# Four modulation slabs split by k tiles between two engines, and the order of work around the first features

## The diff under test

The second half of each of the first four slabs (of the fourth slab, only its last two k tiles) goes to TensorE: the weights themselves are the stationary operand, the column of the condition moves, and the sums land in columns 0 to 15 of bank 2. VectorE keeps the rest of each slab (18 steps instead of 32), and its partial sums are reduced into columns 16 to 31; one more addition joins the two. Block 5, 7 and 9 wait for TensorE's products instead of VectorE's steps, and the counts move accordingly (`ada_steps`). The first weight loads wait for 12 steps, the end of slab 2's first half. The turned vectors move from bank 7 to bank 3, and the turn of the rows waits no longer for their copy. On VectorE the mean stands ahead of slab 0, the rows' scaling behind it, and no conversion stands ahead of the modulation vector; `P_SMALL`'s conversion stands inside the features. On ScalarE the features come ahead of the first conversions of `P_IN1`.

```diff
@@ -322,6 +322,10 @@
 
         return (ada_start_landed[n % 4], 16 * (n // 4 + 1)) if n < 8 else (ada_landed[n % 2], 16 * ((n - 8) // 2 + 1))
 
+    def ada_steps(slab):
+
+        return 4 * slab if slab < 4 else 18 + 8 * (slab - 4)
+
     STEPS = [(h, t) for h in range(HEADS) for t in range(TT)]
 
     block = nc.Block()
...
@@ -363,7 +367,7 @@
                 dst = dst.rearrange("p (k n) -> p k n", k=4)
             sp.dma_start(dst, src).then_inc(raw_landed[b % RAW], 16)
 
-        sp.wait_ge(ada_step, 16)
+        sp.wait_ge(ada_step, ada_steps(3))
         load(0, w2["w_in"].rearrange("(k p) n -> p k n", p=P)[:, :, C_KI:C_U], "small")
         for s, c in enumerate(IN1_COLS):
             for j in range(2):
...
@@ -442,10 +446,12 @@
 
         def ada_block(n):
 
-            if 4 <= n < 10:
-                pool.wait_ge(ada_step, 4 * (n - 3))
+            if 4 <= n < 10 and n % 2:
+                pool.wait_ge(sem["ada_products"], (n - 3) // 2)
+            elif 4 <= n < 10:
+                pool.wait_ge(ada_step, ada_steps(n // 2 - 1))
             elif n >= 10:
-                pool.wait_ge(ada_step, 4 * (n - 1))
+                pool.wait_ge(ada_step, ada_steps(4) + 4 * (n - 9))
             pool.dma_start(ada_buffer(n).rearrange("p (k n) -> p k n", k=4),
                            slab_src(w2["w_ada"], 4 * (n % 2), (n // 2) * W)).then_inc(ada_signal(n)[0], 16)
...
@@ -566,21 +572,37 @@
                 last.then_inc(done, 1)
 
 
+        def ada_product(slab, k0):
+
+            n = 2 * slab + 1
+            pe.wait_ge(*ada_signal(n))
+            for j in range(4):
+                for k in range(k0, 8):
+                    w = ada_buffer(n)[:, (k - 4) * W + j * P:(k - 4) * W + (j + 1) * P]
+                    last = pe.matmul(bank[2][:, 4 * slab + j:4 * slab + j + 1], w, stat[:, 8 + k:9 + k],
+                                     start=(k == k0), stop=(k == 7))
+            last.then_inc(sem["ada_products"], 1)
+
         pe.wait_ge(sem["const_landed"], 16)
+        pe.wait_ge(sem["c_act"], 1)
+        ada_product(0, 4)
+        ada_product(1, 4)
         pe.wait_ge(small_landed, 16 * 12)
-        pe.transpose(bank[7][:, 0:V_ROWS], vec_rows[0:V_ROWS, :], ident[0:V_ROWS, 0:V_ROWS])
+        pe.transpose(bank[3][:, 0:V_ROWS], vec_rows[0:V_ROWS, :], ident[0:V_ROWS, 0:V_ROWS])
         for g in range(CG):
-            last = pe.transpose(bank[7][:, P + g * TAPS:P + (g + 1) * TAPS], tap_rows[:, g * P:(g + 1) * P],
+            last = pe.transpose(bank[3][:, P + g * TAPS:P + (g + 1) * TAPS], tap_rows[:, g * P:(g + 1) * P],
                                 ident[0:TAPS, 0:TAPS])
         last.then_inc(sem["vec_turned"], 1)
-        pe.wait_ge(sem["vec_copied"], 2)
         turn(N_H1, xs_z)
+        ada_product(2, 4)
+        ada_product(3, 6)
         for s in range(4):
-            pe.wait_ge(ada_step, 8 * (s + 1))
+            pe.wait_ge(ada_step, ada_steps(s + 1))
             for j in range(4):
-                last = pe.matmul(bank[2][:, 4 * s + j:4 * s + j + 1], ada_acc[:, s, j * P:(j + 1) * P], ones[:, 0:1],
+                last = pe.matmul(bank[2][:, 16 + 4 * s + j:17 + 4 * s + j], ada_acc[:, s, j * P:(j + 1) * P], ones[:, 0:1],
                                  start=True, stop=True)
         last.then_inc(sem["ada_reduced"], 1)
+        pe.wait_ge(sem["vec_copied"], 2)
         pe.wait_ge(sem["mod_copied"], 1)
 
         pe.wait_ge(lo_ready, P_SMALL + 1)
...
@@ -1095,14 +1115,14 @@
         sumsq(N_H1, x, xs_z)
         rows1(N_H1, x, xs_z)
         conv(P_SMALL)
-        conv(P_IN1, 3)
         act.wait_ge(sem["gains"], 1)
         features(N_H1, f_z, gain1, modT[:, 0:8])
-        conv(P_IN1 + 3)
+        conv(P_IN1, 3)
         for t in range(TT):
             act.wait_ge(*((piece_used, P_SMALL + 1) if t else (acc_done, U_SMALL + 1)))
             act.activation(z[:, t, C_KI:C_U], bank[2 * (U_SMALL % 2) + t][:, 0:SMALL], ACT.Copy)\
                 .then_inc(acc_free[t], 1)
+        conv(P_IN1 + 3)
 
         def slab_out(p, u, c, func, i=0, pair=None, scaled=False):
...
@@ -1465,12 +1485,12 @@
                         last = dve.tensor_scalar(f[:, kt, :], ps, gain[:, kt:kt + 1], shift[:, kt:kt + 1],
                                                  ALU.mult, ALU.add)
                 last.then_inc(nt["feat_dve"], 1)
+            if between is not None:
+                conv(between)
             for g in range(4):
                 dve.wait_ge(nt["hi"], 4 * fi + g + 1)
                 ks = slice(2 * g, 2 * g + 2)
                 dve.tensor_tensor(a_lo[:, ks, :], f[:, ks, :], a_hi[:, ks, :], ALU.subtract).then_inc(nt["lo"], 1)
-                if between is not None:
-                    conv(between + g)
 
         def features_x(n, gain):
...
@@ -1501,35 +1521,35 @@
                 if k == 0:
                     o = dve.tensor_scalar(slot, w, c, None, ALU.mult)
                 else:
-                    dve.wait_ge(ada_step, 8 * slab + k + i * (8 * step))
+                    dve.wait_ge(ada_step, ada_steps(slab) + k + i * (8 * step))
                     o = dve.scalar_tensor_tensor(out=slot, in0=w, scalar=c, in1=slot, op0=ALU.mult, op1=ALU.add)
                 o.then_inc(ada_step, 1)
 
         dve.wait_ge(sem["c_act"], 1)
+        mean(N_H1)
         for s in range(4):
-            for k in range(4):
-                ada_ops(2 * k, s, ada_acc[:, s, :])
+            ada_ops(0, s, ada_acc[:, s, :])
+            ada_ops(2, s, ada_acc[:, s, :])
             if s == 0:
-                mean(N_H1)
-            elif s == 1:
                 rows0(N_H1, x, xs_z)
             elif s == 2:
                 dve.wait_ge(sem["vec_turned"], 1)
-                dve.tensor_copy(vt[:], bank[7][:, 0:V_ROWS]).then_inc(sem["vec_copied"], 1)
-                dve.tensor_copy(taps[:].rearrange("p g k -> p (g k)"), bank[7][:, P:P + CG * TAPS])\
+                dve.tensor_copy(vt[:], bank[3][:, 0:V_ROWS]).then_inc(sem["vec_copied"], 1)
+                dve.tensor_copy(taps[:].rearrange("p g k -> p (g k)"), bank[3][:, P:P + CG * TAPS])\
                     .then_inc(sem["vec_copied"], 1)
-        conv(P_SMALL)
-        conv(P_IN1)
-
+        ada_ops(4, 3, ada_acc[:, 3, :])
+
+        dve.wait_ge(sem["vec_copied"], 2)
         dve.wait_ge(sem["ada_reduced"], 1)
-        dve.wait_ge(sem["vec_copied"], 2)
-        dve.tensor_tensor(modT[:, 0:16], bank[2][:, 0:16], vt[:, V_ADA:V_ADA + 16], ALU.add).then_inc(sem["mod_copied"], 1)
+        dve.tensor_tensor(modT[:, 0:16], bank[2][:, 0:16], vt[:, V_ADA:V_ADA + 16], ALU.add).then_inc(sem["mod_half"], 1)
+        dve.wait_ge(sem["mod_half"], 1)
+        dve.tensor_tensor(modT[:, 0:16], bank[2][:, 16:32], modT[:, 0:16], ALU.add).then_inc(sem["mod_copied"], 1)
         dve.wait_ge(sem["mod_copied"], 1)
         dve.scalar_tensor_tensor(out=gain1[:], in0=modT[:, 8:16], scalar=1.0, in1=vt[:, V_MIX:V_MIX + 8],
                                  op0=ALU.add, op1=ALU.mult).then_inc(sem["gains"], 1)
         dve.wait_ge(sem["gains"], 1)
-        features(N_H1, f_z, gain1, modT[:, 0:8])
-        conv(P_IN1 + 1, 3)
+        features(N_H1, f_z, gain1, modT[:, 0:8], P_SMALL)
+        conv(P_IN1, 4)
 
         def rope_halves(t):
```

More of the change, by code:

```diff
@@ L604, in ada_columns @@
         def ada_columns(s, b):
-            pe.wait_ge(ada_step, 8 * (7 + s))
+            pe.wait_ge(ada_step, ada_steps(7 + s))
             for j in range(4):
@@ L640, in _ @@
                     pe.wait_ge(sem["ki_moved"], 1)
-                    reduce_gate(8 * 6, 0, 4).then_inc(sem["ada_reduced"], 1)
+                    reduce_gate(ada_steps(6), 0, 4).then_inc(sem["ada_reduced"], 1)
                 elif (s, j) == (2, 1):
@@ L838, in feed_forward @@
                     pe.wait_ge(sem["mem_lo"], 4)
-                    reduce_gate(8 * 12, gate_slot, 6).then_inc(sem["ada_reduced"], 1)
+                    reduce_gate(ada_steps(12), gate_slot, 6).then_inc(sem["ada_reduced"], 1)
                 pe.wait_ge(lo_ready, p + kt + 1)
@@ L1058, in rows1, with features @@
             act.activation(dst[:, 1, :], src[:, 1, :], ACT.Copy, scale=stat[:, 5:6]).then_inc(nt["rows1"], 1)
-        def features(n, f, gain, shift, between=None):
+        def features(n, f, gain, shift):
             fi = F_OF[n]
@@ L1660, in _ @@
                         .then_inc(sem["wi_scaled"], 1)
-        dve.wait_ge(ada_step, 8 * 6)
+        dve.wait_ge(ada_step, ada_steps(6))
         dve.memset(conv_in[:, :, 0:PAD], 0.0).then_inc(sem["pad_zeroed"], 1)
```

## The program it belongs to

```python
c_act = jax.nn.silu(c)
mod = c_act @ w_ada[l] + b_ada[l]
sh_m, sc_m, g_m, sh_f, sc_f, g_f = jnp.split(mod, N_MOD, axis=-1)
h = x * lax.rsqrt(jnp.mean(x * x, axis=-1, keepdims=True) + EPS) * norm_mix_g[l]
h = h * (1.0 + sc_m[:, None, :]) + sh_m[:, None, :]
proj = h @ w_in[l]          # 1024 x 5192
...
```

## Where the time went without the edit

| | |
|---|---|
| median of 3 runs | 1062.48 us (1055.23 to 1062.84) |
| profiled execution, its own time | 1062.72 us |
| its span in the trace | 1060.9 us |
| mean granted TensorE clock | 0.942 of full |
| PE / PEld / DVE / ACT busy | 88% / 71% / 61% / 45% |

### Profiler output for the unedited kernel

The page is one execution under the profiler, slowest core; times in us unless marked ns, Lnnn a source line. Parts: engine busy times, 40 slices in busy tenths (PEclk is TensorE's granted clock), DMA queues, the critical chain, the costliest instruction groups (busy, mean ns, idle before and its releaser), DMA issues.

```text
span 1060.9 us, 11930 instructions
## 1 busy us (share of the span) xinstructions
PE 932.9 (88%) x4205; PEld 758.0 (71%) x4205; DVE 645.9 (61%) x1032; ACT 476.4 (45%) x720; POOL 28.8 (3%) x41
## 2 busy tenths in 40 slices
PE   0399876889879999899989899898798999999897
PEld 0388655677667888787878677687676778888786
DVE  4758899964765555567757533466764455555444
ACT  1225441346445455443544544456354355555332
POOL 2001000000000000000000000000000000000000
PEclk9779986898989999999999998899998999999999
DMA  9849651332546556558355522343545056655441
GB/s 341 315 162 334 237 199 40 123 123 98 198 158 197 172 185 198 174 184 277 120 198 181 176 80 86 113 153 126 178 159 159 1 160 197 187 175 191 158 159 40
DMA packets 102854, 178.03 MB, mean 168 GB/s; under 512 B 6286, under 2 KB 52475, under 8 KB 102810
## 3 DMA queue, kind: packets, MB, share of 16 engines
q1 hardware_dynamic: 95994, 151.23, 43.5%
q0 software_dynamic: 6816, 26.22, 6.6%
HBM read 176.39 MB, written 1.05 MB: 167 GB/s over the span
## 4 chain that ended last, share of the span: by engine, by line
PE 70%; DVE 11%; issue 10%; DMA 4%; ACT 3%; POOL 0%; SPq 0%; DVEq 0%; POOLq 0%; ACTq 0%
PE bank L498 18%; PE bank L500 17%; PE bank L499 17%; PE bank L818 9%; DVE conv_out L1614 3%; DVE w_lo L1440 3%; DMA raw_weights<-in_w_in 2%; DMA ada_start<-in_w_ada 2%; ACT w_hi L1039 2%; DVE ada_acc L1505 1%; PE bank L797 1%; PE bank L564 1%; PE bank L687 1%; DMA ada_raw<-in_w_ada 1%; PE bank L990 1%
## 5 line engine op out<-in xcount | busy, mean ns | idle before, releaser
L1440 DVE TENSOR_TENSOR w_lo<-raw_weights,w_hi 128x1024 fp32r<-128x1024 f32 (+1 forms) x277 | 337.3, 1223 | 302.0 <-ACT w_hi L1039 301.5
L1039 ACT ACTIVATE w_hi<-raw_weights 128x1024 fp32r<-128x1024 f32 (+1 forms) x277 | 291.8, 1057 | 381.9 <-PE bank L500 282.5
L498 PE MATMUL bank<-w_hi,a_hi 128*128 128x512 f32 (+1 forms) x864 | 353.4, 409 | 32.4 <-DVE a_lo L1471 12.4
L499 PE MATMUL bank<-w_lo,a_hi 128*128 128x512 f32 (+1 forms) x864 | 344.8, 399 | 0.0
L500 PE MATMUL bank<-w_hi,a_lo 128*128 128x512 f32 (+1 forms) x864 | 344.7, 399 | 0.0
L498 PEld LDWEIGHTS bank<-w_hi,a_hi 128*128 128x128 f32 x864 | 169.5, 196 | 75.8 <-issue 31.0
L500 PEld LDWEIGHTS bank<-w_hi,a_lo 128*128 128x128 f32 x864 | 169.2, 196 | 35.9
L499 PEld LDWEIGHTS bank<-w_lo,a_hi 128*128 128x128 f32 x864 | 169.7, 196 | 32.5 <-issue 0.2
L818 PE MATMUL bank<-w_hi,ff_hi 128*128 128x512 f32 x176 | 55.5, 397 | 6.3 <-DVE hidden_rows L1888 3.2
L818 PE MATMUL bank<-w_lo,ff_hi 128*128 128x512 f32 x176 | 55.1, 395 | 0.0
L818 PE MATMUL bank<-w_hi,ff_lo 128*128 128x512 f32 x176 | 54.7, 392 | 0.0
(11 more groups left out here) (240 smaller groups left out, 808.4 us busy)
## 6 DMA issues: line engine op xcount, KB each, us to landing
raw_weights<-in_w_in SPq DMA_DIRECT2D x40, 1024.0 KB, 5.1
raw_weights<-in_w_ffn_in SPq DMA_DIRECT2D x44, 512.0 KB, 4.6
raw_weights<-in_w_gate_up SPq DMA_DIRECT2D x44, 512.0 KB, 4.3
ada_raw<-in_w_ada POOLq DMA_DIRECT2D x12, 1024.0 KB, 9.2
raw_weights<-in_w_ffn_out SPq DMA_DIRECT2D x9, 1024.0 KB, 5.0
raw_weights<-in_w_down SPq DMA_DIRECT2D x9, 1024.0 KB, 5.0
ada_late<-in_w_ada POOLq DMA_DIRECT2D x8, 1024.0 KB, 7.4
raw_weights<-in_w_out SPq DMA_DIRECT2D x8, 1024.0 KB, 5.1
```

The costliest lines, as they stand in the source:

```text
L498: pe.matmul(ps, hi[:, kt, ts], wh, start=start, stop=False)
L499: pe.matmul(ps, hi[:, kt, ts], wl, start=False, stop=False)
L1039: act.activation(w_hi[:, q % RING, 0:m], raw[:, b % RAW, half * PIECE:half * PIECE + m], ACT.Copy)\
L1440: dve.tensor_tensor(w_lo[:, q % RING, 0:m], raw[:, b % RAW, half * PIECE:half * PIECE + m], w_hi[:, q % RING, 0:m], ALU.subtract).then_inc ...
```

## Timing with the edit

| | before | after |
|---|---|---|
| median of 20 runs each | 1062.58 us (1055.23 to 1064.26) | 1064.13 us (1060.69 to 1067.21) |
| profiled execution, its own time | 1062.72 us | 1065.27 us |
| its span in the trace | 1060.9 us | 1063.5 us |
| PE / DVE busy in the span | 932.9 / 645.9 us | 955.4 / 635.2 us |

What follows compares the result with a forecast made beforehand. Two conversion waits, on VectorE and ScalarE, were taken to bound the start; with reductions ending near 41 us plus 5 to 6 us, TensorE starts near 46.5 instead of 52.18: 1062.5 - 6 = 1056 us, between 1047 and 1063.

Steps and rivals of the forecast that it cites:

- The two waits: Ahead of the narrow product: VectorE in a conversion until 44.26 us, ScalarE's third conversion until 47.16 us; the change removes both.
- The 5 to 6 us from the start of the modulation vector to the narrow product: Ahead of the first big product: this stretch takes 5 to 6 us, as 47.16 to 52.18 us was 5 us.
- VectorE's saved steps: On the slabs: VectorE's 14 saved steps are worth little by themselves, because the weights arrive no sooner.
- a gain at the start would last: From 160 to 212 us VectorE is nearly full, but its work is released earlier too; most of 6 us lasts.
- the sum on TensorE: After block 7 lands near 35 us: half product about 2 us, sixteen reductions 3.84 us, ending near 41 us.
- the pace: TensorE's last half product and reductions: priced by 3.84 us for sixteen matmuls, so eight take about 2 us.
- The chain: On TensorE before the modulation vector: only block 7's half product and the reductions were counted after its landing near 35 us.
- The loads: Block 7's weights: issued about 1 us later than 25.45 us, waiting for block 3's product, and landing near 35 us.
- the way to a slower time: TensorE, in order at half clock, delays blocks 5 and 7, row turn and reductions by some 8 us: about 1066 us.
- the chance of 0.04: Whole kernel: the chance given to a slower time, beside 0.25 for faster by over 1% and 0.71 for within 1%.

## Afterwards

### Why the prediction was wrong

The forecast was 6 us faster, 1056 us, between 1047 and 1063; the median came out at 1064.13 us, 1.5 us slower than before.

**Main cause.** The change gave TensorE the product of the second half of each of four slabs of modulation weights with the condition. These half products stand in its program order ahead of the turn of the scaled rows (two of them) and of the reductions that sum VectorE's share (all four), and run at half clock: TensorE works almost without a gap from 22.44 to 50.74 us, and the reduction that yields the modulation vector ends 11.0 us later than before (50.74 instead of 39.74). That eats the 6.6 us which the new order of conversions takes out between the reduction and the narrow product. With the half products cut to one k tile each and nothing else edited, the kernel took 1057.30 us, 6.8 us less than the change; the kernel before with the new order of conversions alone took 1055.86 us, ratio 0.9941 [0.9924, 0.9957].

**What was right.** The two waits were read rightly: VectorE's conversion ahead of the vector and ScalarE's third conversion held the features, and taking both away moved the narrow product from 52.18 to 45.48 us when done alone. The 5 to 6 us from the start of the modulation vector to the narrow product came out as 5.74 us (50.84 to 56.58). That VectorE's saved steps bring little came true: it waited 1.87 us for block 7, the last half slab, and then 11.65 us for TensorE. That a gain at the start would last was right where there was one: with the new order alone 6.7 us at the start was 6.5 us at the end.

**The step that failed** is the sum on TensorE: from the landing of block 7 near 35 us, a half product of eight matmuls (about 2 us) and sixteen reductions (3.84 us), ending near 41 us. It ended at 50.74. The term that was mis-sized is the pace. It was taken from the reduction of the kernel before, 3.84 us for sixteen matmuls, which the trace shows as 32 passes. Its first passes were still at the pace of half clock, 213 ns from start to start; from 36.4 us on the other 29 came 112 ns apart. In the change the passes of the half products and of the reduction all came 213 ns apart. TensorE's instructions from 36 to 38 us (stretch, length, busy time (instructions), PEclk, DMA share, GB/s), before:

```profile
36.00:38.00 2.00, 2.00 (x19) 1.00 1.02 381
```

and after the change:

```profile
36.00:38.00 2.00, 2.00 (x11) 1.00 1.04 374
```

So the same reduction took 6.97 us, and the eight matmuls 3.55 us instead of 2: 4.7 us together. What raised the clock in the kernel before stays open: by the passes it rose just behind the turn of the rows, and in the change the half product right behind the same turn took 6.83 us.

Two more things were off, and both hang on the pace. The chain: the sum left out that at 35 us TensorE would still be in the half product of block 5 (6.83 us, from 33.67), itself behind block 3's and the turn of the rows; the last half product started at 40.35 us. An estimate: at 112 ns the 80 passes from 33.67 us on would take 9.0 us instead of 17.1 and end near 42.6 us, not far from the forecast's 41. The loads: block 7 was issued 4.3 us later, not 1, because block 3's product took 6.99 us; but VectorE was at work on it at 37.64 us, before TensorE came to it.

The forecast named this very course as the way to a slower time: TensorE at half clock delays the reductions by some 8 us, which makes 1066 us. The delay was 11.0 us. By the forecast's own terms 8 us on its 1056 make 1064, not 1066. That this is near the 1064.13 us measured is luck, since of the 4.4 us by which the narrow product was late 1.5 us remained. The range ended at 1063 us and so left out the course that the forecast had itself described; the chance of 0.04 was for a time over 1% slower, which this course does not reach.

**The clock.** The granted clock reads 1.00 from the start in the trace of the change, and cannot be taken at its word there. The one-column passes came 213 ns apart under it, and the first wide passes (512 columns) lasted 0.63 us and then, with no change in the reading, 0.41 us:

```profile
68.67 0.63 PE L505 MATMUL bank<-w_lo,a_hi 128*128 128x512 f32 x1
...
69.52 0.41 PE L504 MATMUL bank<-w_hi,a_hi 128*128 128x512 f32 x1
```

In the kernel before the same step of the passes falls together with a recorded rise from 0.50 to 1.00, at 67 us:

```profile
66.40 0.63 PE L498 MATMUL bank<-w_hi,a_hi 128*128 128x512 f32 x1
...
67.16 0.39 PE L500 MATMUL bank<-w_hi,a_lo 128*128 128x512 f32 x1
```

With three products of 512 columns put ahead of the first half product and two ahead of the second, those two took 3.76 and 4.03 us, a fall of the clock was recorded early, and the third took its 6.83 us at a recorded 0.50, 1.2 GHz. In the change TensorE had done 28 us of one-column products and turns by 50.74 us and ran at half clock through them. The Trainium skill, "TensorE: Matmul & The Clock Gate", Part 1, says that half rate is the default and that activity releases it; the pace of the first products here, after an idle start, agrees with the first, and the 28 us at half clock are activity that did not release it. The same section of the Trainium skill warns that clock events in traces have been unreliable; in this case the reading ahead of the first recorded change was wrong, by the 213 ns passes under 1.00.

**Why only 1.5 us.** The narrow product starts 4.4 us later, the median is 1.5 us higher (the two profiled executions differ by 2.6 us in span). The first 0.9 us is seen in the rows above: the wide passes began at 62.41 us before and at 66.81 after, and ran at half clock for 4.7 us before and 2.7 us after, so the lag fell from 4.4 to 3.5 us. These are two VectorE steps of the kernel before:

```profile
89.27 0.16 DVE L1662 MEMSET conv_in<- 128x120 f32 x1
...
168.59 0.29 DVE L1730 SCALAR_TENSOR_TENSOR bias_tile<-constants,score 128x128 f32<-128x128 f32 x1
```

The same two steps after the change:

```profile
92.76 0.16 DVE L1682 MEMSET conv_in<- 128x120 f32 x1
...
169.75 0.29 DVE L1750 SCALAR_TENSOR_TENSOR bias_tile<-constants,score 128x128 f32<-128x128 f32 x1
```

The lag is 3.5 us at the first step and 1.2 us at the second. Between them the kernel before ran 126 to 136 us at 0.66 of the clock with 24 TensorE instructions in it, the changed one at 1.00 with 37. That this made the difference is not shown, and it did not last: at the end of the traces the lag is 2.6 us. The kernel with wide products ahead was even 1.8 us earlier than the kernel before at the second step (166.81 us) and ended 2.0 us later (spans 1062.9 and 1060.9 us). Why the rest of the lag comes and goes stays open.

### What to carry to other kernels

Before work goes to an idle engine, lay out that engine's own program order with the new work in it: what stands behind it there, here the row turn and the reductions, is delayed by all of it, and an engine idle by its busy share can become the chain. Price matrix-vector products on TensorE at both paces: the row that the price was taken from ran mostly at full clock, and was off by 1.8 times here (120 against 218 ns a pass). Read the pace from the spacing of the passes, not from the granted clock alone. Moving conversions that nothing on the path needs yet behind work that the path waits for cost nothing and gave 6.5 us where their waits ended last; behind the later reduction the same move showed no clear gain (1064.13 us with it, 1064.82 without). Such a move is worth trying by itself.

### What was not expected of the hardware

A product of a 128 x 128 float32 stationary operand with one moving column showed as two passes, 213 ns from start to start at half clock and 112 ns at full; 28 us of these and of turns, nearly without a gap, went by at half clock. Right behind three wide products the first half product ran at full, and the clock had fallen by its end: the four wide passes behind it took 3.52 us, 0.88 us each, and the mean granted clock from 16 to 20 us was 0.86. In the kernel before and in the changed one the granted clock read 1.00 ahead of the first change that the trace recorded, while the passes were at the pace of half clock.
